# Regrouping TensorE's small mLSTM work between projection units: state pair, transposes and step in one group

**Profiler page.** The page is one execution under the profiler, slowest core; times in us unless marked ns, Lnnn a source line. Parts: engine busy times, 40 slices in busy tenths (PEclk is TensorE's granted clock), DMA queues, the critical chain, the costliest instruction groups (busy, mean ns, idle before and its releaser), DMA issues.

```text
span 1669.7 us, 26868 instructions
## 1 busy us (share of the span) xinstructions
PE 1643.3 (98%) x10083; PEld 1497.1 (90%) x10083; DVE 945.5 (57%) x1745; ACT 631.3 (38%) x1403; POOL 347.9 (21%) x349
## 2 busy tenths in 40 slices
PE   8999999999999999999999999999999999999997
PEld 8999999899998899888978899999999999999996
DVE  5413333443145445763544877777777777766787
ACT  5423333232235423553402443333444443343432
POOL 3002001010001100111000233333333222323354
PEclk9999999999999999999999999999999999999999
DMA  7105354461311132311241111111111111111113
GB/s 219 52 28 135 63 73 87 62 88 27 70 30 26 35 75 45 61 26 26 64 134 50 35 43 51 50 50 50 50 28 48 50 50 50 50 39 37 50 63 114
DMA packets 138795, 99.47 MB, mean 60 GB/s; under 512 B 82377, under 2 KB 128465, under 8 KB 138713
## 3 DMA queue, kind: packets, MB, share of 16 engines
q1 hardware_dynamic: 138712, 98.34, 24.2%
HBM read 88.43 MB, written 11.60 MB: 60 GB/s over the span
## 4 chain that ended last, share of the span: by engine, by line
PE 96%; DVE 2%; DMA 1%; issue 1%; ACT 1%; SPq 0%; POOL 0%; DVEq 0%; POOLq 0%; ACTq 0%
PE bank L889 37%; PE bank L1241 23%; PE bank L1221 6%; PE bank L1274 6%; PE bank L1275 6%; PE bank L1273 6%; PE bank L845 3%; PE bank L1282 2%; PE bank L1074 2%; PE bank L1044 1%; PE bank L946 1%; PE bank L954 1%; PE bank L949 1%; PE bank L991 1%; PE bank L929 0%
## 5 line engine op out<-in xcount | busy, mean ns | idle before, releaser
L1241 PE MATMUL bank<-xT_hi,w_hi 128*128 128x384 f32 (+1 forms) x768 | 250.7, 326 | 1.0 <-DVE xT_lo L1823 1.0
L1241 PE MATMUL bank<-xT_hi,w_lo 128*128 128x384 f32 (+1 forms) x768 | 250.6, 326 | 0.0
L1241 PE MATMUL bank<-xT_lo,w_hi 128*128 128x384 f32 (+1 forms) x768 | 250.5, 326 | 0.0
L889 PE MATMUL bank<-xT_hi,w_hi 128*128 128x384 f32 (+1 forms) x1008 | 193.9, 334 | 0.0
L889 PE MATMUL bank<-xT_hi,w_lo 128*128 128x384 f32 (+1 forms) x1008 | 186.2, 326 | 0.0
L889 PE MATMUL bank<-xT_lo,w_hi 128*128 128x384 f32 (+1 forms) x1008 | 186.1, 326 | 0.0
L889 PEld LDWEIGHTS bank<-xT_hi,w_hi 128*128 128x128 f32 x1008 | 166.7, 188 | 2.7 <-issue 1.0
L889 PEld LDWEIGHTS bank<-xT_lo,w_hi 128*128 128x128 f32 x1008 | 168.8, 188 | 0.0
L2504 POOL TENSOR_TENSOR e<-gain_b,e 128x512 f32<-128x512 f32 x60 | 78.0, 1302 | 435.4 <-ACT gain_b L1752 435.4
L889 PEld LDWEIGHTS bank<-xT_hi,w_lo 128*128 128x128 f32 x1008 | 168.7, 188 | 0.0
L2288 DVE TENSOR_TENSOR x<-bank,x 128x512 f32<-128x512 f32 x210 | 141.9, 689 | 31.6 <-PE bank L1275 30.9
(11 more groups left out here) (259 smaller groups left out, 3007.5 us busy)
## 6 DMA issues: line engine op xcount, KB each, us to landing
raw<-in_w_in SPq DMA_DIRECT2D x64, 256.0 KB, 4.6
raw<-in_w_up SPq DMA_DIRECT2D x16, 1024.0 KB, 5.4
raw<-in_w_down SPq DMA_DIRECT2D x16, 1024.0 KB, 5.0
raw<-in_w_in SPq DMA_DIRECT2D x9, 1024.0 KB, 5.7
xin<-in_x_prompt SPq DMA_DIRECT2D x8, 512.0 KB, 4.6
bc<-gate_rows SPq DMA_DIRECT2D x32, 128.0 KB
Cin<-in_state_C SPq DMA_DIRECT2D x4, 1024.0 KB, 7.9
out<-Cin SPq DMA_DIRECT2D x16, 256.0 KB
```

What stands on the lines that cost most here:

```text
L889: last = nc.tensor.matmul(out, lhsT, rhs, start=(step == 0), stop=(step == 3 * KT - 1))
L1241: last = nc.tensor.matmul(bank[unit_bank(g, u)][:, 0:cn], w[:, 0, k * WCOLS + tile * P:k * WCOLS + (tile + 1) * P], x[:, k, c0:c0 + cn], s ...
```

**Timings so far.**

| what | value |
|---|---|
| median time | 1671.58 us |
| profiled execution: time, span | 1671.4 us, 1669.7 us |
| TensorE matmuls busy | 1643.3 us (98% of the span) |
| TensorE's share of the chain that ended last | 96% |
| VectorE, ScalarE, GpSimd busy | 945.5, 631.3, 347.9 us |
| granted TensorE clock | 0.998 |
| matmuls of the sampled pairs (L991) | 64, 11.2 us, first at 164.5, last at 402.0 us |

**Computes.**

```python
s = jnp.einsum('bhtd,bhsd->bhts', qc, kc) * w
num = w_int[..., None] * jnp.einsum('bhtd,bhde->bhte', qc, C) + jnp.einsum('bhts,bhse->bhte', s, vc)
den = w_int * jnp.einsum('bhtd,bhd->bht', qc, n) + jnp.sum(s, axis=-1)
h = num / jnp.maximum(jnp.abs(den), jnp.exp(-m_row))[..., None]
...
C_new = decay[..., None, None] * C + jnp.einsum('bhs,bhsd,bhse->bhde', wk, kc, vc)
n_new = decay[..., None] * n + jnp.einsum('bhs,bhsd->bhd', wk, kc)
```

**Modification.** The program's order within a step changes on three engines. From the fourth step of a pass on, TensorE does the pair of sampled states, the transposes of the preceding step and the step as one group; then two units, the scores of the next step, and one unit. In the second step, which has no pair, it does transposes and step together. The sampled step takes the transposes ahead of it and keeps its two pairs apart. Since the pair now comes before the step's state update, which overwrites banks 4 and 5, the update waits for VectorE to have read the pair. VectorE does the pair's states at the head of its step, ahead of the next step's exponents, and ScalarE copies the preceding step's transposes out before it works on the step's own output.

```diff
-SLOTS = [[1, 1, 1] for _ in range(NT)]
+SLOTS = [[2, 1] for _ in range(NT)]
 SLOTS[SAMPLE_AT] = [1, 1, 1, 1]
-SLOTS[NT - 1] = [1, 1]
+SLOTS[NT - 1] = [2]
...
 # TensorE, ml_step
                 pe.wait_ge(ml_kw, s + 1)
+                if pairs_before(s + 1):
+                    pe.wait_ge(ml_sc, pairs_before(s + 1))
                 for hh in range(2):
...
 # TensorE, ml_pair
-                done = chunks_before(s + 1)
+                done = chunks_before(s)
                 if g == 0:
                     pe.wait_ge(ml_kz, p + 1)
+                if tile_of_step(s) != i:
+                    pe.wait_ge(ml_kw, s + 1)
+                    pe.wait_ge(ml_sw, s + 1)
...
 # TensorE, mlstm
+                    if pairs and x != SAMPLE_AT:
+                        ml_pair(s, pairs[0])
+                    if x:
+                        ml_transposes(s - 1)
                     if x == SAMPLE_AT:
                         ml_sampled(s)
                     else:
                         ml_step(s)
                     fill(slots[x][0])
-                    if pairs:
+                    if x == SAMPLE_AT:
                         ml_pair(s, pairs[0])
-                    if x:
-                        ml_transposes(s - 1)
-                    fill(slots[x][1])
-                    if x == SAMPLE_AT:
+                        fill(slots[x][1])
                         ml_pair(s, pairs[1])
                         fill(slots[x][2])
...
 # ScalarE, mlstm_act
+                    if x:
+                        ml_third(s - 1)
                     ml_second(s)
                     fill(slots[x][0])
-                    if x:
-                        ml_third(s - 1)
-                    fill(slots[x][1])
                     if x == SAMPLE_AT:
+                        fill(slots[x][1])
                         fill(slots[x][2])
...
 # VectorE, mlstm_dve
+                    if pairs and x != SAMPLE_AT:
+                        sampled_states(p, pairs[0])
                     if x + 1 < NT:
                         ml_exponents(s + 1)
                     ml_second(s)
                     ml_norm(s)
                     fill(slots[x][0])
-                    if pairs:
+                    if x == SAMPLE_AT:
                         sampled_states(p, pairs[0])
-                    fill(slots[x][1])
-                    if x == SAMPLE_AT:
+                        fill(slots[x][1])
                         sampled_states(p, pairs[1])
                         fill(slots[x][2])
```

**Outcome.** New time over old: 1.0022, so close to no change.

The changed kernel took 1675.17 us (median of 16 runs, 1674.63 to 1676.49) against 1671.7 us of the kernel before, measured beside it (16 runs, 1671.12 to 1672.65): +3.5 us, a ratio of 1.0022 with a 95% interval of 1.0014 to 1.0029. The forecast was 1675.2 us.

A forecast was written before the change was run, and what follows sets the result against it. TensorE was taken to bound the kernel, its mLSTM matmuls running almost without idle time. Added waits of 5.4 us less 1.7 us saved gave +3.7 us, 1675.3 us; predicted 1675.2 us, between 1671.0 and 1678.0.

The forecast's parts named there:

- The main cause: At the mLSTM's state update: TensorE waits for VectorE, still behind ScalarE after a split, to update the pair; 5.4 us added.
- six groups: Groups with a split just ahead: fourth, seventh and ninth step of the first pass; fifth, seventh and ninth of the second.
- behind a gate unit: In groups without a split just ahead, VectorE should be in time for the state update, if barely behind a gate.
- 0.9 us for each: At the state update after a split: update due at about 2.8 us, pair's update ends at 3.75, TensorE stands some 0.9.
- the sum had 5.4: State update waits in both passes: three groups in each, 6 x 0.9 = 5.4 us added.
- 1.7 us saved by 14 groups fewer: Seven of nine steps of a pass lose one group; 0.12 us for each over two passes, 14 x 0.12 = 1.7 us saved.
- the 0.12 us: First pass of a unit after pair and transposes takes 1.50 us, the next 1.38: 0.12 us for each group.
- the sum of 3.7 us: Whole kernel: 5.4 us of added waits at the state update less 1.7 us for dropped groups, +3.7 us.
- right large term: The added waits of the state update for VectorE's update of the pair behind a split, 5.4 us.
- wrong small one: The saving from 14 groups fewer in the two passes of the mLSTM, 1.7 us.

**Why the time was right, and which step was not.**

**The main cause was the one forecast.** The kernel became 3.5 us slower because TensorE now stands six times for VectorE, 4.1 us in all. TensorE's state update overwrites the PSUM banks of the pair of sampled states and so has to wait for VectorE to read them. With the pair moved directly ahead of the step, VectorE gets to it late wherever the unit just ahead carries a weight split, because it stands in its own order behind `w_lo`, which waits for ScalarE. With VectorE told to do the pair ahead of `w_lo`, and nothing else altered, the kernel took 1669.37 us instead of 1675.17: 5.8 us, which is more than the whole loss of 3.5 us. With a second pass over `w_lo` at those places it took 1686.84 us, and the six waits 11.7 us.

**How often:** six groups were named by counting units, and six waits of 0.6 to 0.7 us stand in the profile, all at the state update. The groups without a split show none, those behind a gate unit neither, as forecast.

**How much:** 0.9 us for each was forecast, with the update due 2.8 us after the group's start and the pair read by 3.75. The trace has the update due at 2.87 us (204.57 to 207.44 in a group without a wait; the forecast had measured pair and transposes on a group with the shorter transposes of the sampled rows) and begun at 3.74 (220.97 to 224.71). VectorE was done a little sooner than forecast, at 3.59 us (223.69 and 0.87 us more), and TensorE began 0.15 us after it, for which the forecast had no term. With the slower restart it is 0.95 us from pair to unit, so 5.7 us for six, where the sum had 5.4.

**The step that failed: 1.7 us saved by 14 groups fewer.** The forecast read the 0.12 us that the first pass of a unit loses behind the transposes as a price of having the group, and took it off 14 times. But what follows the transposes now pays nearly as much: they took 0.41 us in front of a unit and take 0.49 between pair and step. With the waits removed, a step with one group fewer took 16.37 us from scores to scores, and before the change 16.36. Merging saved nothing that the trace shows.

**What stood in its place** was not foreseen: two old waits of TensorE, 0.38 us at the score transposes of the fifth step of the first pass and 0.78 us at the last transposes of the second pass. Both are gone in the new order. The first goes with the pair's move: VectorE now begins to read that pair at 178.99, long before the scores at 186.91 need its banks, where before it began at 184.87 and the scores stood waiting at 185.88. The second goes with the transposes' move: the step and a unit now lie between the last two sets, which followed one another directly. With the pair alone moved, only the first wait went; with the transposes alone moved, only the second. With the restart they were worth 0.6 and 0.9 us. So the sum of 3.7 us came out with a right large term and a wrong small one whose place another of like size (1.5 us) took, and that the forecast lies within 0.1 us of the median is luck to that extent. Whether these two waits can be had without regrouping, by VectorE's order alone, was not tried.

**What each half does:** the pair ahead of the step alone, without the transposes in between, took 1679.65 us; the transposes ahead alone 1672.06 us, no different from before. In the full change the transposes work as cover: they lie between the pair and the update and are hidden in VectorE's lag. In the last step, from pair to unit, it is 4.49 us with them (400.09 to 404.58) and 4.49 us without (402.95 to 407.44), while the wait is 0.70 us in the one and 1.10 in the other.

The rule behind it is in the Trainium skill, "PSUM — Partial Sum Buffer", section "Engine vs sequencer instructions": VectorE's queue is strictly first in, first out. The traces agree: VectorE began the pair's update 2.72 us after the pair's start when `w_lo` stood ahead of it, and 0.75 us after it when it did not.

**What to carry to other kernels.**

When small work of a saturated engine is moved together, count from its start when the other engine can free the buffer that the last piece overwrites, and look at what stands ahead in that engine's own order, not at how busy it is: VectorE was 57% busy and cost 5.8 us. Moving one instruction of the helper ahead of a long one that waits for a third engine may be worth more than the regrouping: here it was worth 5.8 us, and the kernel came out 2.1 us below the one before. And a gap at a change between kinds of matmul is only saved if what follows instead does not pay it too.

**What the runs showed of the hardware.**

Waits of TensorE of 0.6 to 0.7 us left the granted clock at 1.00 in 6 us around each of the six (220 to 226 us of the changed kernel is one), and so did the waits of 1.0 to 1.1 us with the pair moved alone. With waits of 1.9 to 2.0 us, in the kernel with the second pass over `w_lo`, the clock fell behind two of six: after one the next eight matmuls took 2.92 us from start to start (263.82 to 266.74), after another, of the same length, 1.59 us (228.78 to 230.37). The mean granted clock from 262 to 268 us, behind the first, was 0.72, and then 1.00 again. So the longer waits cost more than their length: the mLSTM became 10.7 us longer where the waits themselves grew by 7.6. The Trainium skill, "TensorE: Matmul & The Clock Gate", section "Part 1: The HAM clock gate", has two levels, 1.2 and 2.4 GHz, set by how busy TensorE was of late; the pass at nearly half pace agrees with that.
